# First tiles of an eight-core attention and convolution block: order of scaling, copies, transposes and weight loads

## The diff under test

In the first slots VectorE now scales slot f before it copies slot f-1, and copies the gain rows in ScalarE's place; TensorE transposes slots 0, 1 and 2 ahead of the first K and V work and takes the quarters of K and V in another order; convolution projections 0 and 1 move to between slots 4 and 6; the halo becomes slot 6 instead of 4. The K and V weights are issued as x tiles 0, 1 and 2 land, and the first convolution weight right behind them. The second K and V weights' gain product waits for single quarters of the last own projection. The last block's filling is spread over all its steps, and in the last tile's norm the gain is multiplied in ahead and the last product is shared by VectorE and ScalarE.

```diff
@@ -20,7 +20,7 @@
-HALO = 4
+HALO = 6
@@ -45,10 +45,10 @@
-S1_COUNT = {4: 1, 5: 1, 17: 2, 18: 2, 19: 2}
+S1_COUNT = {3: 1, 4: 1, 17: 2, 18: 2, 19: 2}
 S1_COUNT.update({f: 1 for f in list(range(8, 17)) + list(range(20, NFR))})
 S1_FIRST = {f: sum(S1_COUNT.get(i, 0) for i in range(f)) for f in range(-1, NFR)}
-S1_HALO = {5: 0, 23: 1}
+S1_HALO = {7: 0, 23: 1}
 XT_AT = {8: (0,), 9: (1,), 10: (2,), 11: (3,), 12: (4,), 13: (5,), 15: (6,), 16: (8, 9), 17: (7,)}
@@ -82,7 +82,7 @@
-        return 0 if s == 0 else min(n, 3 + s)
+        return min(n, s + 1) if s else 0
@@ -108,7 +108,7 @@
-FIRST_HALVES = 7
+FIRST_HALVES = 6
@@ -381,10 +383,12 @@
                     sp.wait_ge(v_hn, front_of(t - 4 if t <= 6 else t - 3) + 1)
+                if f == 4:
+                    sp.wait_ge(d_wkv[1], 16)
                 if f == 5:
-                    sp.wait_ge(d_wkv[1], 16)
-                if f == 6:
-                    sp.wait_ge(d_wkv[3], 16)
+                    sp.wait_ge(d_wkv[2], 16)
+                if f == 7:
+                    wait_x(sp, 5)
                 done = d_xh if f == HALO else d_x3 if f == 3 else d_x[ring(f) % 3]
@@ -414,12 +418,16 @@
             sp.dma_start(out=IDF, in_=ident_d).then_inc(d_id, 16)
-            for f in range(5):
+            for f in range(4):
                 load_x(f)
+            load_x(HALO)
             for dst, src in ((GQ[:, :], gq_d), (GK, gk_d), (CONVW, convw_d), (CONVB, convb_d)):
                 sp.dma_start(out=dst, in_=src).then_inc(d_const, 16)
+            load_tabk(0)
             sp.dma_start(out=GCOL, in_=gcol_d).then_inc(d_gcol, 16)
-            for f in range(5, NFR):
+            for f in range(4, NFR):
+                if f == HALO:
+                    continue
                 if f == NOT + 1:
@@ -427,8 +435,6 @@
                 load_x(f)
-                if f == 6:
-                    load_tabk(0)
                 if f == 7:
@@ -450,9 +456,12 @@
             t = NOT - 1
-            for db in range(4):
+            for db in (0, 2, 1, 3):
                 c = slice(db * 512, (db + 1) * 512)
-                sp.wait_ge(v_yo, t + db + 1)
+                if db < 2:
+                    sp.wait_ge(v_yo, t + db + 1)
+                else:
+                    sp.wait_ge(a_yo, db - 1)
                 sp.dma_start(out=y[t * 128:(t + 1) * 128, c], in_=XO[t % 3][:, c]).then_inc(d_y[t % 3], 16)
@@ -504,6 +513,8 @@
                                     start=(kc == 0), stop=(kc == KC - 1))
+                    if t == NOT - 1 and kc in (3, 7, 11):
+                        ins.then_inc(s_kq, 1)
                 if 3 in quarters:
@@ -652,29 +663,37 @@
             front_transposes(1)
+            front_transposes(2)
             kv_project(1, (0,))
-            front_transposes(2)
             kv_project(2, (0,))
-            kv_project(1, (1,))
-            kv_project(2, (1,))
-            kv_project(3, (0, 1))
             front_transposes(3)
+            kv_project(3, (0,))
             for i in range(1, 4):
+                kv_project(i, (1,))
+            kv_project(4, (0, 1))
+            for i in range(1, 5):
                 kv_project(i, (2,))
-            kv_project(4, (0, 1, 2))
-            front_transposes(4)
             for i in range(1, 5):
                 kv_project(i, (3,))
-            for f in range(4, NFR):
+            front_transposes(4)
+            conv_project(0, range(KC))
+            kv_project(5)
+            front_transposes(5)
+            conv_project(1, range(KC))
+            kv_project(6)
+            front_transposes(6)
+            pe.wait_ge(v_ht, 7)
+            k_transposes(0, 5)
+            for f in range(6, NFR):
                 if f < NOT:
...
                         pe.wait_ge(v_halo, S1_HALO[f - 1] + 1)
-                    if f >= 6 and f % 2 == 0:
+                    if f % 2 == 0:
                         pe.wait_ge(a_kt, (f - 6) // 2 + 1)
                     front_transposes(f + 1)
-                if f > 4 and f != NOT + 1:
+                if f > 6 and f != NOT + 1:
                     kv_project(f)
-                if f >= 5 and f % 2 == 1:
+                if f % 2 == 1:
                     pe.wait_ge(v_ht, min(f + 2, NOT + 1))
@@ -715,6 +734,7 @@
             for k in range(NBLK):
+                first = 0 if k else 8
                 for s in range(NST):
@@ -724,7 +744,8 @@
                         scores(e + 1)
-                    for hq in range(max(fill_upto(k, s), 0 if k else FIRST_HALVES), fill_upto(k, s + 1)):
+                    for hq in range(max(fill_upto(k, s), first if e else FIRST_HALVES),
+                                    max(fill_upto(k, s + 1), first)):
                         fill(k, *divmod(hq, 8))
@@ -845,24 +866,29 @@
             act.wait_ge(a_warm, 1)
-            front_square(0)
-            for b in range(4):
-                act.wait_ge(s_gb, b + 1)
-                act.copy(out=GB[:, b * 512:(b + 1) * 512], in_=PS[:, b, :]).then_inc(a_gb, 1)
-            front_square(1)
-            front_square(2)
+            for f in range(3):
+                front_square(f)
             front_copy(0)
+            front_square(3)
+            front_copy(1)
             for f in range(NFR):
...
                     conv_evict(n)
-                if f < NOT:
+                if 1 <= f < NOT:
                     front_copy(f + 1)
-                if f >= 3 and f % 2 == 1:
+                if f == 2:
+                    front_square(4)
+                if f == 2:
+                    v_copy(0)
+                    k_squares(0)
+                if f >= 5 and f % 2 == 1:
                     v_copy((f - 3) // 2)
                     k_squares((f - 3) // 2)
-                if f + 3 <= NOT:
+                if f == 3:
+                    front_square(5)
+                if 3 <= f <= NOT - 3:
                     front_square(f + 3)
@@ -915,6 +941,12 @@
                                func=AF.Square, accum_out=RL[:, db:db + 1]).then_inc(a_osq, 1)
+            act.wait_ge(p_opow, NOT)
+            act.wait_ge(v_xg, 4)
+            for db in (2, 3):
+                c = slice(db * 512, (db + 1) * 512)
+                act.activation(out=XO[(NOT - 1) % 3][:, c], in_=XO[(NOT - 1) % 3][:, c], func=AF.Copy,
+                               scale=RL[:, 7:8]).then_inc(a_yo, 1)
@@ -947,8 +979,6 @@
                     dve.wait_ge(s_tr, f - 1)
-                if f == 0:
-                    dve.wait_ge(a_gb, 4)
                 dve.scalar_tensor_tensor(out=HNB[f % 2][0:n, :], in0=x_buf(f)[0:n, :],
@@ -963,6 +993,9 @@
                     dve.wait_ge(d_gcol, 16)
+                if c < 3:
+                    dve.wait_ge(s_kq, c + 1)
+                else:
                     dve.wait_ge(s_kv, NOT)
@@ -1129,19 +1162,26 @@
             dve.tensor_copy(out=IDENT[:, :], in_=IDF).then_inc(v_id, 1)
+            for b in range(4):
+                dve.wait_ge(s_gb, b + 1)
+                ch(dve.tensor_copy(out=GB[:, b * 512:(b + 1) * 512], in_=PS[:, b, :]))
+            ch_wait()
             front_ms(0)
             front_scale(0)
-            front_copy(0)
-            front_ms(1)
-            front_scale(1)
-            for f in range(NFR):
+            for f in range(1, 4):
+                front_ms(f)
+                front_scale(f)
+                front_copy(f - 1)
+            for f in range(2, NFR):
+                if f < 8:
+                    front_copy(f + 1)
                 if f + 2 <= NOT:
...
                     conv_evict(n)
-                if f < NOT:
+                if 8 <= f < NOT:
                     front_copy(f + 1)
@@ -1161,9 +1201,12 @@
                     dve.wait_ge(v_const, 1)
-                if f >= 3 and f % 2 == 1:
+                if f == 2:
+                    qk_ms(0)
+                    k_post(0)
+                if f >= 5 and f % 2 == 1:
                     qk_ms((f - 3) // 2)
-                if f >= 4 and f % 2 == 0:
+                if f >= 6 and f % 2 == 0:
                     k_post((f - 4) // 2)
@@ -1234,16 +1277,21 @@
                                          op=ALU.add))
+                if db >= 1:
+                    c = slice((db - 1) * 512, db * 512)
+                    dve.tensor_tensor(out=xo[:, c], in0=xo[:, c], in1=GFIN[:, c], op=ALU.mult).then_inc(v_xg, 1)
             dve.wait_ge(a_osq, t + 4)
...
                               op0=ALU.add, op1=ALU.mult).then_inc(v_oms, 1)
+            dve.tensor_tensor(out=xo[:, 1536:2048], in0=xo[:, 1536:2048], in1=GFIN[:, 1536:2048],
+                              op=ALU.mult).then_inc(v_xg, 1)
             dve.wait_ge(p_opow, t + 1)
-            dve.wait_ge(v_oa, t + 4)
-            for db in range(4):
+            dve.wait_ge(v_xg, 4)
+            for db in (0, 1):
                 c = slice(db * 512, (db + 1) * 512)
-                dve.scalar_tensor_tensor(out=xo[:, c], in0=xo[:, c], scalar=RL[:, 7:8], in1=GFIN[:, c],
-                                         op0=ALU.mult, op1=ALU.mult).then_inc(v_yo, 1)
```

(32 more changed lines are left out.)

## The computation

```python
D_MODEL, BATCH, SEQ = 2048, 4, 4096          # 8 query heads, 2 kv heads, head_dim 128
SPLIT_SIZES = (1024, 256, 256, 1024, 1024, 1024, 1024, 1024)

def reference(x, norm_in, w_in, q_norm, k_norm, conv_w, conv_b, w_out, norm_final):
    ...
    hn = rmsnorm(h, norm_in[layer])
    proj = jnp.einsum('bsd,de->bse', hn, w_in[layer])
    q, k, v, g_attn, cb, cc, cx, g_conv = jnp.split(proj, split_idx, axis=-1)
    attn = gqa_attention(q, k, v, q_norm[layer], k_norm[layer], tables) * jax.nn.silu(g_attn)
    conv = short_conv(cb, cc, cx, conv_w[layer], conv_b[layer]) * jax.nn.silu(g_conv)   # cb * conv3(cc * cx)
    mixed = jnp.concatenate([attn, conv], axis=-1)
    h = h + jnp.einsum('bse,ed->bsd', mixed, w_out[layer])
    ...
    return rmsnorm(h, norm_final)
```

## Where the time went without the edit

| what | value |
|---|---|
| median of 3 runs | 1549.69 us |
| profiled execution, its own time | 1551.53 us |
| its span on the slowest core (core 0) | 1550.0 us |
| spans of the other seven cores | 1539.2 to 1545.8 us |
| TensorE matmul busy | 1497.8 us (97%) |
| ScalarE / VectorE busy | 806.5 us (52%) / 547.9 us (35%) |
| TensorE busy in 0 to 20, 20 to 40, 40 to 60, 60 to 80 us | 7.13, 15.91, 14.28, 18.05 us |
| granted TensorE clock there | 1.00, except 0.66 in 50 to 60 us |
| TensorE busy in 80 to 140, 140 to 160, 160 to 200 us | 59.06, 17.33, 39.62 us |
| share of DMA engines busy, 100 to 120, 120 to 140, 140 to 160, 200 to 250 us | 0.76, 0.67, 0.96, 0.92 |

### Its profile

One profiled execution on the slowest core, in us unless ns is written; L12 is line 12 of the kernel. 1 busy time (PEld: TensorE's weight loads), 2 busy tenths in 40 slices (PEclk: granted clock), 3 DMA queues, 4 the chain that ended last, 5 costly groups with the idle time before them and its releaser, 6 DMA issues.

```text
span 1550.0 us, 34955 instructions; the slowest of 8 cores (1539.2 to 1550.0 us)
## 1 busy us (share of the span) xinstructions
PE 1497.8 (97%) x13457; PEld 960.2 (62%) x13696; DVE 547.9 (35%) x1179; ACT 806.5 (52%) x1167; POOL 122.3 (8%) x188
## 2 busy tenths in 40 slices
PE   5899999999999999999999999999999999999997
PEld 3445444666676776777767777677776776444443
DVE  4576435413322243223322242123421333233333
ACT  4553453455666566666666666656666567111111
POOL 1111122000000000000000100000000011000000
PEclk9999999999999999999999999999999999999999
DMA  9778988012011211201201421120120138344332
GB/s 213 211 197 191 257 205 203 20 22 47 10 22 24 54 22 22 49 10 41 48 9 22 78 54 22 22 49 11 41 49 9 22 61 163 132 156 163 149 150 109
DMA packets 30437, 129.39 MB, mean 83 GB/s; under 512 B 3762, under 2 KB 6210, under 8 KB 21570
## 3 DMA queue, kind: packets, MB, share of 16 engines
q0 software_dynamic: 12096, 44.05, 17.0%
q1 hardware_dynamic: 18180, 83.09, 15.6%
HBM read 154.39 MB, written 16.78 MB: 110 GB/s over the span
## 4 chain that ended last, share of the span: by engine, by line
PE 92%; DMA 3%; DVE 2%; issue 2%; ACT 0%; POOL 0%; DVEq 0%; SPq 0%; POOLq 0%; ACTq 0%
PE PS L559 27%; PE PS L592 15%; PE PS L534 15%; PE PS L744 14%; PE PS L579 14%; PE PS L505 5%; DMA MIX<-wkv 2%; DMA MIX<-x_own 2%; DVE MIX L952 1%; PE PS L471 1%; PE PS L528 0%; PE PS L521 0%; PE PS L566 0%; DVE MIX L968 0%; ACT PG L889 0%
## 5 line engine op out<-in xcount | busy, mean ns | idle before, releaser
L889 ACT ACTIVATE PG<-PS,SMALL 128x1024 bf16<-128x1024 f32 x512 | 570.1, 1114 | 374.7 <-PE PS L579 374.1
L559 PE MATMUL PS<-HN,WR 128*128 128x512 bf16 x1751 | 438.9, 379 | 2.5
L592 PE MATMUL PS<-V,PG 128*128 128x129 bf16 x4096 | 316.7, 220 | 1.9 <-ACT PG L889 1.8
L592 PEld LDWEIGHTS PS<-V,PG 128*128 128x128 bf16 x4096 | 267.1, 98 | 80.2 <-issue 3.8
L559 PEld LDWEIGHTS PS<-HN,WR 128*128 128x128 bf16 x1792 | 171.4, 98 | 191.9
L534 PEld LDWEIGHTS PS<-WQA,HN 128*128 128x128 bf16 x4096 | 245.9, 98 | 44.6
L534 PE MATMUL PS<-WQA,HN 128*128 128x128 bf16 x4096 | 264.6, 219 | 0.0
L744 PE MATMUL PS<-HN,MIX 128*128 128x512 bf16 x754 | 175.0, 379 | 0.7
L579 PE MATMUL PS<-OGQ,KT 128*128 128x512 bf16 x435 | 135.7, 379 | 4.0
L579 PE MATMUL PS<-QT,KT 128*128 128x512 bf16 x433 | 135.1, 379 | 4.2
L744 PEld LDWEIGHTS PS<-HN,MIX 128*128 128x128 bf16 x768 | 75.1, 98 | 90.6
(11 more groups left out here) (136 smaller groups left out, 1189.5 us busy)
## 6 DMA issues: line engine op xcount, KB each, us to landing
WR<-wcv POOLq DMA_DIRECT2D x28, 512.0 KB, 5.2
MIX<-x_oth SPq DMA_DIRECT2D x11, 1024.0 KB, 10.4
MIX<-x_own SPq DMA_DIRECT2D x10, 1024.0 KB, 8.7
WQA<-x_own SPq DMA_DIRECT2D x10, 1024.0 KB, 6.8
TAB<-tabq SPq DMA_DIRECT2D x32, 256.0 KB, 3.1
PG<-x_own SPq DMA_DIRECT2D x6, 1024.0 KB, 4.8
HN<-wout POOLq DMA_DIRECT2D x12, 512.0 KB, 11.7
WR<-x_own SPq DMA_DIRECT2D x6, 1024.0 KB, 4.8
```

Source lines behind the costliest of these rows:

```text
L559: ins = pe.matmul(out=PS[:, conv_bank(n), :], lhsT=WC[w_home(wi)][:, kc, :], rhs=HN[:, b, kc, :], start=(kc == 0), stop=(kc == KC - 1))
L592: ins = pe.matmul(out=PS[:, 4 + qt // 2, (qt % 2) * 256:(qt % 2) * 256 + 129], lhsT=PT[e % 3][:, i, qt * 128:(qt + 1) * 128], rhs=V1[:, h ...
L889: act.activation(out=PT[e % 3], in_=PS[:, 2 * (e % 2):2 * (e % 2) + 2, :], func=AF.Exp, bias=NEGB, scale=1.0).then_inc(a_ex, 1)
```

## Timing with the edit

Run time went up by 0.55%.

The changed kernel took 1557.4 us (median) against 1548.83 us for the kernel before, timed together; the ratio is 1.0055 with a 95% interval of 1.0041 to 1.0069. Times are medians of all executions; ratios leave out executions in which cores were held at a lower clock for long, save in the first and fourth experiment, where every execution had such cores, and for the fifth the two without them are given, as in its two others a pair of cores took about 1570 us.

What follows compares the result with a forecast made beforehand. TensorE, busy for 97% of the span, was taken as the bound, so only its idle times could yield gains: 4 + 1.5 + 0.5 + 0.5 = 6.5 us, of which 6 were taken, giving 1543.7 us, range 1535.5 to 1549.3.

Steps and rivals of the forecast that it cites:

- the balance of the start: First slots: earlier scaling and the filled gap, less two new waits, were to give 3 to 5 us net.
- an earlier scaling: Ahead of the second transposes: scaling before the copy was to win back about 3 of 4.38 us without work.
- a filled gap: TensorE's 5.45 us gap ending at 54.66 us: the first convolution and two K and V projections were to fill it.
- two new waits: Slots 6, 7 and 8, transposed nearly back to back: copy, mean square, power, scaling were to cost 3 to 4 us each.
- the 2.6 us wait at the second weights: TensorE's wait at the switch to the second K and V weights; perhaps 1.5 us of it was to be saved.
- The tail: Last tile: splitting four products of 2.74 us between two engines, issues still in a row, was to give 0.5 us.
- the filling: Last block: spreading its convolution was to give about 0.5 us.
- the quarter-wise release: Second K and V weights: releasing them by quarters was to take perhaps 1.5 us of the 2.6 us wait.
- The named way to a loss: Late copies and new waits cost 10 us, not 7; other half's tile transfers set the pace: 1553 us; slower overall 0.06.

Runs made afterwards that it cites:

- the first: Changed kernel with the K and V projection of slot 6's turn moved between the transposes of slots 7 and 8: 1579.2 us, ratio 1.0197 to the kernel before.
- fourth experiment: Changed kernel with that projection between slots 7 and 8, ScalarE's slot 1 copy before slot 3's squares, tile 4's load not held for weights: 1579.93 us, ratio 1.0206.
- the fifth: Changed kernel with the first slots' order of before, halo at slot 4, all else as changed: 1548.60 and 1547.86 us; kernel before, 1547.57 to 1548.55 us.

## Review

### Why the prediction was wrong

The forecast was 1543.7 us, a gain of 6; the kernel lost 8.6 us (1557.4 against 1548.83). The main cause is the new order of the first slots. With everything of the change kept but that order, the kernel took 1547.86 and 1548.60 us, as before; with that order kept and the weights loaded as before, it took 1561.0 us. What the order does is in the trace: the halo and slots 7 and 8 are transposed without a projection between them, so TensorE waits 0.5, 3.7, 4.45 and 1.2 us there, 9.9 us in all. The clock falls to 1.2 GHz in these waits, so that two sets of transposes take 1.86 instead of 1.05 us and the next projection 3.8 to 5.5 instead of 3.6. From the transposes of tile 4 to those of tile 8 the old order had waits of its own, 3.1 to 7.5 us by core, most of which are gone. Over that stretch, as means of the eight cores, TensorE's waits grew from 4.9 to 10.8 us and its matmul time from 23.6 to 26.5 us (0.55 us of it the halo's transposes, which stood ahead of this stretch before). With the 1.3 us by which tile 4 is late, this makes up the 10.2 us by which the transposes of tile 8 start later (83.4 against 73.2).

The step that failed is the balance of the start, put down as a gain of 3 to 5 us. Its own terms do not give that: about 3 us from an earlier scaling and 5.45 from a filled gap, less 7 for two new waits, leave about 1.5. Measured, the gains came to 2.7 us (4.0 us of old waits gone, less the 1.3 lost by tile 4), and the cost to 12.8 us (9.9 of waits, 2.9 of longer matmul time).

- *Two new waits of 3 to 4 us each, by the path of copy, mean square, power and scaling, 7 us together.* Rightly seen and undersized. They are 3.7 and 4.45 us, almost the same on all eight cores. What ended the first was not this path but ScalarE's copy of the transposed keys, behind its squares of another tile. The second is the serial path from one slot's transposes to the next: copy 0.69, mean square 0.14, power 0.55, scaling 2.35 us and the hand-overs between them. Before, the mean square and the power stood ahead of the copy, and a projection of 3.6 us covered copy and scaling. The sum left out the smaller waits beside the halo's copy and its convolution (0.5 and 1.2 us) and the clock. The clock is the smaller part: with unused matmuls in the two waits it stayed at its upper level there, and the kernel took 1556.14 us.
- *The early scaling gives about 3 us, the filled gap 5.45.* Of these 8.45 us, the 2.7 came. Slot 1's transposes do come earlier (20.3 instead of 22.2 us, mean of the cores), slot 3's by 3 us, but tile 4's come later, 46.0 instead of 44.7. Its squares wait for its landing until 40.0 and 41.5 us on two cores looked at; before, they began at 36.3 to 36.6 us. With ScalarE's copy moved ahead of its squares, slot 2 came 3.4 us earlier and the time stayed at 1557.06 us: what is won ahead of tile 4 is waited away at tile 4. What brings tile 4 in late is the new order of the loads: with the new slot order and the weights loaded as before, its transposes came at 42.2 us, ahead of the 44.7 of before, but then TensorE waited 3.7 to 8.6 us by core for the first convolution weight. A gain at the start counts only where the next tile and the next weight are there.
- *The 5.45 us gap, and the 2.6 us wait at the second weights, as price of the old order.* Both were read on the profiled slowest core alone, and there both are gone. On the other cores the first wait was 0 to 5.1 us and the second 0 to 0.9 us. The slowest core was no model of the rest: cores differed by 11 us before and by 5 us after, and the change slowed those that had been quick.
- *The tail gives 0.5 us, the filling 0.5, the quarter-wise release 1.5.* From the first scores to the end every core but one of before takes 1256.7 to 1256.9 us in both kernels, so tail and filling together give 0.2 us. The filling gave its 0.5: from the first scores to the last residual sum, where nothing else differs, the mean fell from 1247.2 to 1246.6 us. The tail lost 0.3: from that sum to the end the mean rose from 9.8 to 10.1 us. There GpSimd's power took 0.86 instead of 0.55 us, and issuing the four stores in 1.79 instead of 2.32 us did not bring the end nearer, as the stores filled the DMA engines in either kernel. From tile 8 to the first scores the mean is 213.3 us before and 213.1 after: the release gives about nothing on the mean, though on the core where its wait had been read this stretch fell from 216.6 to 212.4 us.
- *The named way to a loss: late copies and new waits cost 10 us instead of 7, and the transfers of the other half's tiles then set the pace, 1553 us.* The first half came true and more, the second did not: the 10.2 us at tile 8 are 10.0 us at the first scores, so TensorE still set the pace.

The move of one projection between slots 7 and 8 removed the 4.45 us wait and brought slot 9 in 3.6 us earlier on the mean of the cores (79.8 against 83.4), which bears out that mechanism, but it left the rest of the loss. The kernel took 1579.2 us all the same, since in every execution some cores then stood at a granted clock of 0.81. How much of the remainder belongs to the halo's new place, how much to the places of the convolution projections, and how much to VectorE's copying ahead of the mean square in these slots, wasn't tried apart.

### What to carry to other kernels

Before work is reordered, write down for each pair of neighbouring steps the serial path through the other engines and the work that the bound engine has in between: here about 4.5 us of path met no work at all, and an earlier start elsewhere could not pay for it. A step that brings the full path but no work, such as a halo of two rows that still costs a 2.34 us scaling, probably belongs where much other work stands ready (this was not tried). Read a wait on all cores before its removal is counted as a gain.

### What the runs showed of the hardware

With one projection moved, TensorE's granted clock stood at 0.81, which is neither 0.50 nor 1.00, for some 150 us on six of eight cores of the profiled execution while TensorE was busy nearly throughout, and went back to 1.00 at about 232 us with TensorE as busy as before (44.0 of 44 us in 236 to 280 us on core 0); a projection of 16 matmuls took 4.37 instead of 3.62 us and these cores took 1575 to 1577 us against 1550.5 and 1552.7 us on the other two. The Trainium skill (TensorE: Matmul & The Clock Gate, Part 1) tells of a third level of 13/16, a peak-current limit of a whole die under dense matmuls on several cores. The level agrees with the 0.81 here; that it takes the whole die does not, since cores 0 and 1 had it and cores 2 and 3 of the same die did not. Why this kernel falls into it and the changed one mostly doesn't was not found.

The clock went to 1.2 GHz in the wait ahead of slot 7, and keeping TensorE busy in the two waits ahead of slots 7 and 8 moved the fall to the next gap on six of eight cores (0.50 between 80 and 88 us) instead of removing it.

GpSimd's power on one column took 0.86 us in the tail of all eight cores when VectorE multiplied two SBUF operands at the same time, and 0.55 us on all eight before, where VectorE stood idle beside it. Beside a VectorE sum with one operand in PSUM it took 0.55 us too (65.48 us on core 5 of the changed kernel). The Trainium skill (SBUF — State Buffer, Who interferes with whom) says that VectorE and GpSimd share a port pair, which a VectorE operation with two SBUF inputs also holds against GpSimd's reads; the trace agrees, by 0.31 us.
